# S5 tables made in halves over nine key tiles, and the first key product placed inside a turn of x blocks

## The diff under test

The table of phases is started after tile 1 and the powers after tile 7; both end by tile 14 instead of tile 13. A complex product can be made in two halves, real and imaginary, of three instructions each, which may stand after different tiles. The number of DVE instructions and their shapes are the same. On PE the product of tile 0 now stands between parts 0, 1 and parts 2, 3 of `block_turn(1)`.

```diff
--- before.py
+++ after.py
@@ -71,8 +71,12 @@
 GATE_EVERY = 3
 
 
-POWERS_AT = {3: slice(0, 2), 5: slice(2, 3), 7: slice(3, 4)}
-PHASES_AT = {9: (1, 2, 4, 8, 16), 11: (32, 64), 13: (128,)}
+
+
+BOTH, REAL, IMAG = (0, 1), (0,), (1,)
+PHASES_AT = {1: ((1, BOTH),), 3: ((2, BOTH), (4, BOTH)), 5: ((8, BOTH), (16, BOTH)), 7: ((32, REAL),),
+             9: ((32, IMAG), (64, REAL)), 11: ((64, IMAG),), 12: ((128, REAL),), 13: ((128, IMAG),)}
+POWERS_AT = {7: ((0, BOTH),), 11: ((1, BOTH),), 12: ((2, REAL),), 13: ((2, IMAG),), 14: ((3, BOTH),)}
 CHOICE = 4
 S5_AT = 3
 RGS = 3
@@ -1075,13 +1079,11 @@
             def k_(i):
                 return s5c[:, i, :]
 
-            def complex_product(dst, left, right, tmp):
-                link(dve.tensor_tensor(dst[0], left[0], right[0], ALU.mult))
-                link(dve.tensor_tensor(tmp, left[1], right[1], ALU.mult))
-                link(dve.tensor_tensor(dst[0], dst[0], tmp, ALU.subtract))
-                link(dve.tensor_tensor(dst[1], left[0], right[1], ALU.mult))
-                link(dve.tensor_tensor(tmp, left[1], right[0], ALU.mult))
-                link(dve.tensor_tensor(dst[1], dst[1], tmp, ALU.add))
+            def complex_product(dst, left, right, tmp, parts=(0, 1)):
+                for part in parts:
+                    link(dve.tensor_tensor(dst[part], left[0], right[part], ALU.mult))
+                    link(dve.tensor_tensor(tmp, left[1], right[1 - part], ALU.mult))
+                    link(dve.tensor_tensor(dst[part], dst[part], tmp, ALU.add if part else ALU.subtract))
 
             norm_tiles((0, 1))
 
@@ -1171,16 +1173,17 @@
 
             def s5_powers(steps):
 
-                for first, n, by, src in power_steps[steps]:
+                for step, parts in steps:
+                    first, n, by, src = power_steps[step]
                     complex_product([t[:, :, first:first + n, :] for t in powers], src, [wide(v, n) for v in by],
-                                    product_view(n))
-
-            def s5_phases(sizes):
-
-                for m in sizes:
+                                    product_view(n), parts)
+
+            def s5_phases(steps):
+
+                for m, parts in steps:
                     complex_product([phase[:, :, c, m:2 * m] for c in (0, 1)], [phase[:, :, c, 0:m] for c in (0, 1)],
                                     [phase[:, :, c, m - 1:m].to_broadcast([P, NST, m]) for c in (0, 1)],
-                                    product_t[:, 0:NST * m].rearrange("p (i t) -> p i t", i=NST))
+                                    product_t[:, 0:NST * m].rearrange("p (i t) -> p i t", i=NST), parts)
 
             dve.wait_ge(act_setup, 5)
             s5_constants()
@@ -1597,11 +1600,11 @@
                     turn(label + (k,), [x_tile[(first + r) % 4][:, c * P:(c + 1) * P]
                                         for c in (2 * k, 2 * k + 1) for r in (0, 1)])
 
-            def block_turn(b):
+            def block_turn(b, parts=range(4)):
 
                 first = R * (b + 1)
                 pe.wait_ge(normed, first + 2)
-                for k in range(4):
+                for k in parts:
                     if b >= 2:
                         pe.wait_ge(*h_consumed(b - 1, k))
                     elif k >= 2:
@@ -1670,11 +1673,15 @@
                 turn(("key", g), [k_dup[g % 2][:, P * h:P * (h + 1)] for h in range(3)])
 
             for b in range(NB):
-                if b + 1 < NB:
+                if b == 0:
+                    block_turn(1, (0, 1))
+                elif b + 1 < NB:
                     block_turn(b + 1)
                 for k in (2, 3):
                     pe.wait_ge(*h_consumed(b, k))
                 for g in (2 * b, 2 * b + 1):
+                    if g == 1:
+                        block_turn(1, (2, 3))
                     if g >= 2:
                         pe.wait_ge(rope_summed, 2 * R + g - 1)
                         pe.wait_ge(v_taken, g - 1)
```

## What the kernel has to compute

```python
h = layer_norm(x, ln_emb_g, ln_emb_b)
proj = h @ w_in[i]
u_s5, x_rg, g_rg, q, k, v, qi, ki, wi = jnp.split(proj, pts, axis=-1)
...
# S5: diagonal complex state, discretised; the tables hold its powers and phases
step = jnp.exp(log_step.astype(jnp.float32))[:, None]
mag = jnp.exp(lr * step)
ar = mag * jnp.cos(li * step)
ai = mag * jnp.sin(li * step)
...
bbr = cr[..., None] * br - ci[..., None] * bi
bbi = cr[..., None] * bi + ci[..., None] * br
...
# sparse attention: rotated keys for the indexer and for the attention itself
k = rope(k, cos, sin)
ki = rope(ki[:, :, None, :], cos, sin)[:, :, 0]
```

## Baseline

| what | us |
|---|---|
| time, median of 3 runs (range) | 769.43 (769.27 to 770.02) |
| profiled execution: its own time, and its span on the slowest core | 770.06, 768.3 |
| spans of the 8 cores | 753.6 to 768.3 |
| PE, DVE, ACT, GpSimd busy in the span | 689.9, 467.2, 378.4, 360.5 |
| first product of the key stage starts, first indexer product (L1712) starts | 64.10, 180.86 |
| `rope` of tile 15 starts on DVE | 177.80 |
| a phase doubling of m = 1, 2, 4, 8, 16 (six instructions each) | 1.26, 1.27, 1.36, 1.56, 1.95 |
| a phase doubling of m = 32, 64, 128 | 2.76, 4.36, 7.55 |
| power steps 0, 1, 2, 3 (six instructions each) | 2.75, 2.75, 4.35, 7.55 |

### One profiled run, no edit

One profiled execution on the slowest core, in us unless ns is written; L12 is line 12 of the kernel. 1 busy time (PEld: TensorE's weight loads), 2 busy tenths in 40 slices (PEclk: granted clock), 3 DMA queues, 4 the chain that ended last, 5 costly groups with the idle time before them and its releaser, 6 DMA issues.

```text
span 768.3 us, 9134 instructions; the slowest of 8 cores (753.6 to 768.3 us)
## 1 busy us (share of the span) xinstructions
PE 689.9 (90%) x3236; PEld 548.1 (71%) x3236; DVE 467.2 (61%) x844; ACT 378.4 (49%) x668; POOL 360.5 (47%) x339
## 2 busy tenths in 40 slices
PE   3997998899989999999278798799899999999995
PEld 2755765677868888888156577588777888888884
DVE  5876688878999749999979787533512111111114
ACT  3132422325766797888274145744644343544342
POOL 3111121100014577788822353243457688788883
PEclk9887888778878888999769899999999999999998
DMA  8933464163001111110402000047646465655611
GB/s 258 326 110 110 137 158 143 56 164 110 0 1 55 55 56 55 56 56 0 110 1 83 1 2 1 15 165 229 230 124 189 154 195 182 190 179 189 193 57 55
DMA packets 22781, 85.46 MB, mean 111 GB/s; under 512 B 2640, under 2 KB 5072, under 8 KB 20048
## 3 DMA queue, kind: packets, MB, share of 16 engines
q1 hardware_dynamic: 22736, 84.88, 35.7%
HBM read 73.33 MB, written 9.44 MB: 108 GB/s over the span
## 4 chain that ended last, share of the span: by engine, by line
PE 63%; DVE 25%; ACT 5%; issue 3%; POOL 3%; DMA 1%; DVEq 0%; POOLq 0%; SPq 0%; ACTq 0%
PE bank L1625 24%; PE bank L1616 10%; PE bank L1618 9%; PE bank L1617 9%; DVE hits_long L1284 5%; PE bank L1591 5%; PE bank L1712 3%; PE bank L1765 2%; DVE stats L1023 1%; DVE area_d L1328 1%; DVE cand_i L1301 1%; ACT area_b L919 1%; POOL rstd L512 1%; POOL area_l_parts L672 1%; PE bank L1610 1%
## 5 line engine op out<-in xcount | busy, mean ns | idle before, releaser
L1625 PE MATMUL bank<-area_a,area_b 128*128 128x256 f32 x512 | 126.5, 413 | 0.0
L1625 PEld LDWEIGHTS bank<-area_a,area_b 128*128 128x128 f32 x512 | 106.8, 209 | 17.3
L672 POOL TENSOR_TENSOR area_l_parts<-area_b,area_l_parts 128x1024 fp32r<-128x1024 f32 x36 | 86.4, 2422 | 22.5 <-ACT area_l_parts L910 22.5
L672 POOL TENSOR_TENSOR area_l_parts<-area_c,area_l_parts 128x1024 fp32r<-128x1024 f32 x34 | 80.7, 2399 | 27.9 <-ACT area_l_parts L910 27.9
L1625 PE MATMUL bank<-area_d,area_a 128*128 128x320 f32 x256 | 87.4, 506 | 0.0
L1616 PE MATMUL bank<-area_l_parts,keys_parts 128*128 128x512 f32 x208 | 82.9, 398 | 1.7 <-POOL area_l_parts L672 1.4
L1617 PE MATMUL bank<-area_l_parts,keys_parts 128*128 128x512 f32 x208 | 81.6, 392 | 0.0
L1618 PE MATMUL bank<-area_l_parts,keys_parts 128*128 128x512 f32 x208 | 81.6, 392 | 0.0
L1625 PEld LDWEIGHTS bank<-area_d,area_a 128*128 128x128 f32 x256 | 56.2, 225 | 24.2 <-issue 0.7
L1284 DVE TENSOR_SCALAR_CACHE_REDUCE hits_long<-scores,cand_i 128x2048 f16<-128x2048 f32 x31 | 72.7, 2346 | 1.0
L1530 DVE SCALAR_TENSOR_TENSOR area_d<-area_d,bank 128x256 f32<-128x256 f32 x22 | 9.3, 421 | 101.1 <-ACT area_d L997 101.0
(11 more groups left out here) (316 smaller groups left out, 1486.6 us busy)
## 6 DMA issues: line engine op xcount, KB each, us to landing
area_b<-in_ffn_w_up SPq DMA_DIRECT2D x22, 512.0 KB, 4.2
area_c<-in_ffn_w_up SPq DMA_DIRECT2D x22, 512.0 KB, 4.2
area_b<-in_x_seq SPq DMA_DIRECT2D x16, 512.0 KB, 8.6
h_spill<-area_a SPq DMA_DIRECT2D x8, 1024.0 KB, 6.1
area_a<-h_spill SPq DMA_DIRECT2D x8, 1024.0 KB, 5.7
area_b<-in_ffn_w_down SPq DMA_DIRECT2D x12, 512.0 KB, 4.0
area_c<-in_ffn_w_down SPq DMA_DIRECT2D x10, 512.0 KB, 4.2
ring<-in_w_out SPq DMA_DIRECT2D x8, 512.0 KB, 4.3
```

Of the source, the lines that this page charges most:

```text
L672: pool.tensor_tensor(low, ring_of(m)[0], high.bitcast(f32), ALU.subtract).then_inc(split_low, 1)
L1625: return pe.matmul(dst, left, right, start=start, stop=stop)
```

## Timing with the edit

New time over old: 0.9892, so faster.

The changed kernel takes 763.29 us (median of 10 runs) against 769.43 us (median of 10) before. The ratio of the runs that count is 0.9892, interval 0.9869 to 0.9914, that is 8.3 us less, or a time near 761.1 us; it leaves out four runs of 775 to 777 us in which one die ran at a lower clock, and the other six lie between 758.3 and 763.3 us. The profiled execution took 763.87 us; its slowest core spans 761.8 us, against 768.3 us before.

What follows compares the result with a forecast made beforehand. PE and DVE bound the kernel by turns, DVE setting the key stage's end: last rope near 171.5 us instead of 179, some 7.5 us gained, less 1 to 2.5 for restart, net about 5.7. Predicted 763.8 us, range 761.8 to 766.8.

Steps and rivals of the forecast that it cites:

- some 13 us in which it waited for PE: Key stage: DVE stood idle about 13 us waiting for PE, 4.04 us of it before tile 1's rope.
- a pause of some 8 us: Before PE's last key turn: the 7.55 us power step after tile 14 delays the last rope, idling PE some 8 us.
- The sum as written: DVE from about 63 us: norms, ropes and S5 products of about 105 us, plus 5 to 6 us of idle left.
- alone doesn't set the end: First block: tile 1's product ending near 70.5 us instead of 75.4 doesn't set the end by itself; DVE does.
- the holes in DVE's work: DVE's idle waits for PE, filled by the earlier product and the first phases after tiles 1, 3 and 5.
- the restart after the pause: Head of the indexer's products: PE restarts at the lower clock after its long idle, costing 1 to 2.5 us.
- its 5.7 us: Whole kernel: net gain of about 5.7 us, after part of some 7.5 us gained is given back.
- since all that follows is chained to these products: After the indexer's products: the net gain of about 5.7 us carries on to the kernel's end.
- The ways to a loss: Late block 3 x tiles or a low indexer-stage clock: 7 us go back, time near 771 us; slower has chance 0.04.
- X tiles coming late: Block 3's x tiles, their buffers free 1 us later, keep nearly saturated DVE waiting; 7 us go back.
- A clock that stays low through the indexer stage: Indexer stage: the clock stays low after PE's long idle; 7 us go back, time near 771 us.

## Afterwards

### Why the prediction was right and wrong

What happened: the main cause of the gain is the key product of tile 0, moved into a stretch in which PE waited 3.23 and 1.54 us for the rotation of the queries. DVE could rotate the keys of tile 1 at 70.16 us instead of 75.60, and DVE, which does norms, rotations and S5 products in one queue, is the engine that sets the end of the key stage. Two variants part the change, one with only the product moved and one with only the S5 products spread over more tiles. On cores with a granted clock of 0.81 in the key stage and the full clock for most of the indexer's products, the last of these products came 149.0 to 149.3 us after the first transpose of block 1's x with the moved product alone, 148.4 to 149.4 with the whole change, 154.5 and 154.8 with the spread alone, and 154.1 to 155.1 before. So on such cores the moved product brings 5.6 us and the spread nothing that reaches this point: it lets these products start 1.8 us earlier (117.5 against 119.3 us), and they take as much longer. The variants ran on a second chip, the other two on the first.

**Who bounds the stage.** The forecast took DVE as the engine that sets the end, with some 13 us in which it waited for PE. Right: 12.9 us before, 5.4 us after, and the start of the indexer stage moved by as much (7.7 us). On all 56 cores of seven traces from three chips, of both kernels and of three variants, this start came 111.7 to 112.3 us plus DVE's waits for PE and for x tiles after the first transpose. With a DVE step of 7.55 us left out it came 7.8 us sooner.

**The schedule.** Following the engines tile by tile gave the last rope done near 171.5 us, no wait of PE before tile 14 and then a pause of some 8 us. Measured: 171.7 us, waits of 0.68 and 0.21 us, and 8.88 us. Small things were off. The sum as written, from 63 us on 105 us of work and 5 to 6 of idle, gives 173 to 174 us; it counts a low key for the first and the last tile, and the work measured 103.0 us. PE's waits for rotated keys began with the turn of tile 4 (1.05 us at 103.40), not with tile 6. The product of tile 1 was to end at 70.5 us and ended at 69.4, as no stretch at half clock stood before it any more.

**Which part carries it.** The forecast said of the earlier product that it "alone doesn't set the end", and gave the holes in DVE's work to the product and the first phases together. On cores at 0.81 this step failed: the moved product alone took DVE's waits for PE from 12.9 to 6.0 us and the end by the whole 5.6 us, and the spread alone took the waits to 11.7 only. It swaps short waits of PE for one long one: PE's waits for DVE in the key stage were 8.6 us with the moved product alone and 9.8 us with the spread added. On cores at the full clock the spread may do more: DVE waited 4.3 to 5.5 us for PE with the spread alone, 1.7 and 2.7 with the moved product alone, and, on a third chip with spells at 0.81, 0 to 1.5 with the whole change against 6.7 to 10.7 before. What of the spread's part reaches the end there isn't settled.

**What is given back.** The forecast put the restart after the pause at 1 to 2.5 us. The indexer products took 31.6 us on average after, 29.5 on the cores at full clock before, 2.1 us more. The size was right, the reason only half. Part of it is the restart: with the spread alone the products took 31.0 us, the first 4.2 to 4.6 of them at 0.5, and with the moved product alone 29.7 to 30.0, the first 4.8 to 7.0 at 0.81. These 1.2 us about equal the 1.5 us by which the spread alone starts the stage earlier. The rest is the earlier start itself, since the full clock came at 184 us as before, and some 11 us of products instead of 3 lie ahead of it. The forecast didn't have this term, so that its 5.7 us meet the 5.6 measured at this point is in part luck.

**The size.** The forecast was 763.8 us, that is 5.7 us less, in a range of 761.8 to 766.8. The comparison on the first chip gave 8.3 us, a time near 761.1, just outside the range; on a third chip the kernel gained 6.1 us. The step that failed here is that all cores were treated as one, and that the gain at the indexer's products was carried to the end one to one, "since all that follows is chained to these products". The time is that of the slowest core, and before the change this was one that kept the granted clock of 0.81 through the indexer stage, with 33.4 us of products; after the change none did. For the slowest cores of the two traces the last of these products moved by 9.8 us (158.2 to 148.4), of which 4 us are clock. Then 3.1 us were lost again: from there to the end core 1 needed 554.0 us before and core 0 557.1 us after, with 0.81 from 221 to 374 us. That leaves 6.7 us. Cores with the same clock history gained less: with the full clock at 184 us and 0.81 from 221 to 226 us on until 370 to 379 us, the time from the first transpose to the end of the kernel was 708.9 and 708.1 us before (cores 2 and 3) and 704.0 to 705.5 us after (cores 0, 1, 4, 5). They were 8.1 us ahead at the first indexer product, 5.9 us at the last one, and 3.8 us at the end. By these cores alone the time would be near 765.6 us, an estimate from 769.43 less 3.8 us, inside the range. The changed clock history of the slowest core takes the traced gain from 3.8 to 6.7 us; the rest of the 8.3 no trace explains.

**What stays open.** Whether the change causes the other clock pattern or merely met it. That the pause of 8.9 us brings the full clock isn't supported: four cores of the kernel before were given it at 184 us with no wait over 1.05 us ahead, six cores with the moved product alone at 179 to 181 us, and two cores with the pause taken out at 180 us. No trace on the other two chips showed a core at 0.81 all through the indexer stage, but of these only the third chip has traces of both kernels, and there the clock changed back and forth in both. Nor is it settled where behind the indexer stage the 2.1 us go, why the comparison gave 1.8 us more than the two traced executions (768.3 less 761.8 us), or why six runs of the changed kernel spread over 758.3 to 763.3 us, where ten of before lie within 768.7 and 770.3.

**The ways to a loss** that were named. X tiles coming late showed up small: DVE waited 0.3 to 2.0 us for them with the moved product alone, and 0 to 1.1 us with the whole change, where it makes the first phases at that moment. The reason given, buffers that come free 1 us later, was wrong: the tiles were asked for 9.4 us after the first transpose, against 9.7 us before, and DVE came for them sooner. A clock that stays low through the indexer stage was met before the change on four cores, and not after it.

### What to carry to other kernels

When two engines wait for each other by turns, add up the waits of the one whose queue must be empty before the stage can end. Here what shortened those waits started the next stage as much earlier, and what shortened the other engine's didn't. Look first for independent work that stands behind a wait in program order at the head of the stage; moving it added no instruction here, and shifted everything behind it. Then follow the gain to the end of the kernel: on cores with the same clock history 8.1 us at the start of the indexer stage were 5.9 at its end and 3.8 at the end of the kernel. In a program on eight cores, compare cores with the same clock history before crediting a change with a difference between slowest cores.

### What the runs showed of the hardware

PE had three granted clocks: 1.0, 0.81 and 0.5, the first and the last being 2.4 and 1.2 GHz. The 0.81 level was held for long stretches while PE was busy nearly throughout, and the pattern differed between cores, and between chips with one and the same program. On the first chip all cores had it in the key stage. On the second, cores 0 to 5 of the kernel with the spread alone had the full clock there and cores 6 and 7 had 0.81, and the first indexer product came after 116.5 to 117.7 us on the former and after 123.6 and 123.8 us on the latter. That is nearly as much as the change itself brings. The stretches at 0.5 followed PE's waits: in the kernel before, 16 transposes took 3.31 us after the wait of 3.50 us, 3.35 us after that of 2.06 us, and 2.27 or 2.28 us elsewhere. With the moved product the half-clock stretch at 59 to 66 us, which followed the waits for the query ropes, is gone: two products of 16 matmuls took 5.43 us each where both had taken 11.46, and the last eight transposes of that block 1.56 us where they had taken 1.11 and 1.12. So the move brought 5.9 us at the start of the indexer stage and not the 4.5 us that I had expected of it, which is about the two waits alone.
